# The first step of a blocked triangular inversion: one VectorE multiply becomes two GpSimd multiplies, and the matrix is read in place

**Trace summary.** The page is one execution under the profiler, slowest core; times in us unless marked ns, Lnnn a source line. Parts: engine busy times, 40 slices in busy tenths (PEclk is TensorE's granted clock), DMA queues, the critical chain, the costliest instruction groups (busy, mean ns, idle before and its releaser), DMA issues.

```text
span 3547.7 us, 68887 instructions
## 1 busy us (share of the span) xinstructions
PE 3418.8 (96%) x30164; PEld 3361.7 (95%) x30164; DVE 2243.1 (63%) x3639; ACT 1624.6 (46%) x2351; POOL 58.7 (2%) x78
## 2 busy tenths in 40 slices
PE   7999999999999999999999999988998999999997
PEld 7999999999999889899999999988998999999997
DVE  5655556556666777686666555686546876666555
ACT  5544444444445434364444444463443554444443
POOL 0000000000000000000000000001000000000000
PEclk9999999999999999999999999999998999999998
DMA  6554555554553323255555555542443555555663
GB/s 232 168 173 166 184 173 179 182 176 166 174 186 131 108 85 102 96 173 189 184 185 185 186 182 184 183 136 79 167 151 105 173 190 191 196 193 197 193 193 129
DMA packets 162782, 587.43 MB, mean 166 GB/s; under 512 B 18160, under 2 KB 18160, under 8 KB 162224
## 3 DMA queue, kind: packets, MB, share of 16 engines
q1 hardware_dynamic: 160848, 575.06, 48.5%
q0 software_dynamic: 1632, 7.96, 0.7%
HBM read 580.85 MB, written 2.10 MB: 164 GB/s over the span
## 4 chain that ended last, share of the span: by engine, by line
PE 53%; DVE 8%; ACT 1%; issue 0%; POOL 0%; ACTq 0%; DVEq 0%; POOLq 0%
PE bank L1997 16%; PE bank L1999 16%; PE bank L1998 16%; DVE pairs L2757 2%; DVE xs L2873 1%; PE bank L2179 1%; PE bank L2166 1%; DVE xs L2871 1%; DVE xr L2761 0%; PE bank L2012 0%; PE bank L2013 0%; PE bank L2014 0%; DVE xr L2841 0%; PE bank L2156 0%; DVE xs L2787 0%
## 5 line engine op out<-in xcount | busy, mean ns | idle before, releaser
L1997 PE MATMUL bank<-xr,pairs 128*128 128x256 f32 (+1 forms) x5920 | 1680.4, 284 | 45.1 <-DVE pairs L2757 29.4
L1998 PE MATMUL bank<-xr,pairs 128*128 128x256 f32 (+1 forms) x5920 | 1657.1, 280 | 0.0
L1999 PE MATMUL bank<-xr,pairs 128*128 128x256 f32 (+1 forms) x5920 | 1656.8, 280 | 0.0
L2432 ACT ACTIVATE pairs<-raw 128x1024 fp32r<-128x1024 f32 x1108 | 1144.4, 1042 | 1001.3 <-PE bank L1999 829.1
L2757 DVE TENSOR_TENSOR pairs<-raw,pairs 128x1024 fp32r<-128x1024 f32 x1108 | 1310.6, 1201 | 391.1 <-ACT pairs L2432 389.4
L1997 PEld LDWEIGHTS bank<-xr,pairs 128*128 128x128 f32 x5920 | 1123.2, 190 | 56.5 <-DVE pairs L2757 32.1
L1998 PEld LDWEIGHTS bank<-xr,pairs 128*128 128x128 f32 x5920 | 1127.5, 190 | 1.7
L1999 PEld LDWEIGHTS bank<-xr,pairs 128*128 128x128 f32 x5920 | 1121.6, 189 | 0.0
L1997 PE MATMUL bank<-parts,pairs 128*128 128x256 f32 x1792 | 501.4, 280 | 0.4 <-DVE parts L2761 0.4
L1999 PE MATMUL bank<-parts,pairs 128*128 128x256 f32 x1792 | 499.6, 279 | 0.0
L1998 PE MATMUL bank<-parts,pairs 128*128 128x256 f32 x1792 | 499.6, 279 | 0.0
(11 more groups left out here) (587 smaller groups left out, 3057.0 us busy)
## 6 DMA issues: line engine op xcount, KB each, us to landing
raw<-in_w_in SPq DMA_DIRECT2D x176, 512.0 KB, 4.9
raw<-in_gate SPq DMA_DIRECT2D x176, 512.0 KB, 5.8
raw<-in_val SPq DMA_DIRECT2D x176, 512.0 KB, 4.3
raw<-in_down SPq DMA_DIRECT2D x160, 512.0 KB, 4.4
raw<-in_l_w_in SPq DMA_DIRECT2D x146, 512.0 KB, 4.1
raw<-in_w_out SPq DMA_DIRECT2D x64, 512.0 KB, 4.6
raw<-in_l_w_out SPq DMA_DIRECT2D x64, 512.0 KB, 3.9
raw<-in_v_in SPq DMA_DIRECT2D x48, 512.0 KB, 4.9
```

The costliest lines, as they stand in the source:

```text
L1997: mm(o, wh[:, q, :], rh[:, k, :], start=begin and q == 0, stop=False)
L1998: mm(o, wh[:, q, :], rl[:, k, :], start=False, stop=False)
L1999: last = mm(o, wl[:, q, :], rh[:, k, :], start=False, stop=end and q == c - 1)
L2432: e.activation(pair_of(n)[0], v3(raw_of(n), widths[n] // slices[n]), ACT.Copy).then_inc(*hi_made(n))
```

**Starting point.**

| what | value |
|---|---|
| median of 3 runs | 3549.48 us (3528.69 to 3551.67) |
| the profiled execution: its time, its span | 3549.48 us, 3547.7 us |
| PE busy | 3418.8 us, 96% of the span |
| DVE busy | 2243.1 us, 63% |
| ACT busy | 1624.6 us, 46% |
| POOL busy | 58.7 us, 2%, 78 instructions |
| chain that ended last | PE 53%, DVE 8%, ACT 1%, POOL 0% |

**Computes.**

```python
def rwkv7_recurrence(r, w, k, v, a_vec, b_vec):        # 16 heads, 256 tokens
    def step(st, inp):
        r_t, w_t, k_t, v_t, a_t, b_t = inp
        sa = jnp.einsum('bhvk,bhk->bhv', st, a_t)
        st = st * w_t[:, :, None, :] + sa[..., None] * b_t[:, :, None, :] + v_t[..., None] * k_t[:, :, None, :]
        return st, jnp.einsum('bhvk,bhk->bhv', st, r_t)
...
def gated_delta_rule_chunked(q, k, v, g, beta):        # 8 heads, 256 tokens
...
    a_mat = jnp.where(strict, jnp.einsum('bnhid,bnhjd->bnhij', k_beta, k) * decay, 0.0)
    t_mat = a_mat + jnp.eye(CHUNK, dtype=jnp.float32)
    solve = lambda rhs: lax.linalg.triangular_solve(t_mat, rhs, left_side=True, lower=True, unit_diagonal=True)
    value = solve(v * beta[..., None])
    k_cum = solve(k_beta * jnp.exp(gc)[..., None])
```

**Patch.** GpSimd adds the identity to M in place instead of writing I + M into XT, and then makes the masked first level T64 itself, in two multiplies, one for each half of the partitions. VectorE is left with the transpose of T64 into X. TensorE reads I + M from M's own place. The mask of the first level becomes a block-diagonal 128 x 128 constant, so that each half reads its own columns; the buffer of constants grows by 64 columns.

```diff
-    [..., ("lvl1t", 64), ("ident2", 64), ("gmask", 256)],
+    [..., ("lvl1t", 128), ("ident2", 64), ("gmask", 256)],
...
-    put("lvl1t", np.tile(lv[0].T, (2, 1)))
+    put("lvl1t", np.block([[lv[0].T, 0 * lv[0]], [0 * lv[0], lv[0].T]]))
...
         def inv_p(j, n, bk):
...
-                        last = mm(p4[b, g, :], j.XT[b, g, 64:128], j.X[b, g, :], start=True, stop=True)
+                        last = mm(p4[b, g, :], j.MT[b, g, c], j.X[b, g, :], start=True, stop=True)
...
         def inv_x(j, n, bk):
...
-            w.wait_ge(*vec["inv_XT", j.id, n - 1])
+            w.wait_ge(*(vec["inv_XT", j.id, n - 1] if n > 1 else pool["inv_XT", j.id]))
...
         def inv_first(j):
-            w.wait_ge(*pool["inv_I", j.id])
+            w.wait_ge(*pool["inv_XT", j.id])
             w.on(j.inv_after)
-            e.tensor_tensor(j.T64, j.XT[:, :, 64:128], h4(C("lvl1t")), MUL).then_inc(*vec("inv_XT", j.id, 0))
-            w.wait_ge(*vec["inv_XT", j.id, 0])
             e.transpose(j.X, j.T64).then_inc(*vec("inv_X", j.id, 0))
...
         def inv_start(j):
...
             for b, c in HALVES:
-                last = e.tensor_tensor(j.XT[b, :, 64:128], j.MT[b, :, c], h4(C("ident2"))[b], ADD)
+                last = e.tensor_tensor(j.MT[b, :, c], j.MT[b, :, c], h4(C("ident2"))[b], ADD)
             last.then_inc(*pool("inv_I", j.id))
             w.wait_ge(*pool["inv_I", j.id])
+            for b, c in HALVES:
+                last = e.tensor_tensor(j.T64[b], j.MT[b, :, c], h4(C("lvl1t", c.start, c.stop))[b], MUL)
+            last.then_inc(*pool("inv_XT", j.id))
+            w.wait_ge(*pool["inv_XT", j.id])
```

More of the change, by code:

```diff
@@ L74 @@
     [("rot128", 128), ("cos", 256), ("sin", 256), ("dlb", 512), ("nam", 64)],
-    [("bones", 128), ("rot64", 128), ("causal", 256), ("lvl", 6 * 64), ("lvl1t", 64), ("ident2", 64), ("gmask", 256)],
+    [("bones", 128), ("rot64", 128), ("causal", 256), ("lvl", 6 * 64), ("lvl1t", 128), ("ident2", 64), ("gmask", 256)],
 ]
```

**Forecast.** The prediction took TensorE to bound the kernel: waits for the first X growing 5 to 10 us in all, with little back from VectorE's relieved 5 us, sum to about 6 us, giving 3555 us, range 3533 to 3570 us.

**After the run.** Run time went up by 0.53%.

| | before | after |
|---|---|---|
| median, lowest to highest, runs | 3525.6 us, 3518.41 to 3554.13, 20 | 3551.98 us, 3524.94 to 3574.21, 20 |
| span of the profiled execution | 3547.7 us | 3560.6 us |
| PE busy | 3418.8 us | 3426.6 us |
| POOL busy, instructions | 58.7 us, 78 | 78.2 us, 102 |

The ratio of the times is 1.0053, with a 95% interval of 1.0027 to 1.0079: the changed kernel is slower, by 0.0053 x 3525.6 = 19 us by this first comparison.

A forecast was written before the change was run, and what follows sets the result against it.

The forecast's parts named there:

- the chain grows by about 1.0 us in each inversion: Start of each inversion: two half-height GpSimd multiplies replace one VectorE multiply before the first X, 2 x 0.72 - 0.44 = 1.0 us.
- reading in place takes nothing off: GpSimd's additions before the first X: the same ones are made, only to another address, so no time is saved.
- the ten gaps: TensorE's idle 11.9 us ended by the first transpose: perhaps five to ten waits, each growing about 1.0 us, 5 to 10 in all.
- the forecast of 6 us: Whole kernel: the sum of the longer TensorE waits and the little that VectorE gives back, about 6 us slower.
- VectorE gives back little: All twelve inversions: VectorE is relieved of 12 x 0.44 = 5 us, but stands in its queue until GpSimd is through.
- The way to a slower end: GpSimd's 3.03 us "issue" gap with the new instructions in all twelve inversions: 48 us, 3597 us; slower by over 1%: chance 0.05.
- the forecast of 3555 us: Whole kernel: predicted time after the change, about 6 us slower, with chance 0.92 for within 1%.

**Why the prediction was right on the whole, and which steps missed.**

The main cause of the slowdown that belongs to the change is the longer chain to the first X. Two half-height multiplies on GpSimd now follow two half-height additions there. In the RWKV layer there are two bursts in which up to three inversions start close together and TensorE has no weight tiles left to work on; there it waits for the first X (the matrix that the first product needs) 8.0 us in all instead of 4.0 us, and behind most of these waits its granted clock falls. The stretch that holds both bursts takes 142.8 us instead of 135.4 us, 7.4 us more: 4.3 us of idle time and 3.1 us because the same products run at a mean clock of 0.96 instead of 0.99. A second trace of the changed kernel had 142.5 us. With the multiply put back on VectorE alone the stretch took 137.5 us, with the multiplies made twice 150.9 us, with one full-height multiply on GpSimd instead of two half-height ones 135.5 us.

The rest of the 19 us by which the means differ in the first comparison (ratio 1.0053) is not explained by that chain. In the feed-forward stretch after the bursts the same 5598 matmuls take 659.5 or 634.6 us at the full clock, in traces of the changed kernel alone, and the times of both kernels form two clusters some 25 us apart. In the first comparison 12 of 20 runs of the changed kernel lay in the upper cluster against 4 of 20 of the kernel before; in a second, later one, 4 of 12 against 11 of 23, and there the ratio was 0.9997. Like cluster against like, the changed kernel took 4 to 9 us more both times. What follows the feed-forward stretch, the gated-delta layer among it, took 1288.3 us in the trace of the kernel before and 1292.5 and 1291.0 us in two traces of the changed one. But it took 1287.0 and 1290.2 us in two more that differ from the changed kernel only by small matmuls in the RWKV bursts, so nothing there can be put down to the change.

Point by point:

- That the chain grows by about 1.0 us in each inversion was right. From the clearing of the buffer to the first product it went from 2.77 to 3.71 us in the job where the chain of waits shows it, and the four waits grew by 4.0 us.
- That reading in place takes nothing off is contradicted by no run. With the multiply back on VectorE and the matrix still read in place, the RWKV stretch stayed 2.1 us above that of the kernel before; VectorE makes two half-height operations there in place of one, and how much of the 2.1 us is that was not taken apart.
- That the ten gaps are five to ten distinct waits, which grow by 5 to 10 us in all, missed. Of the ten gaps four were before matmuls and six before weight loads, so there were four waits of the matmuls, three in the RWKV bursts and one in the gated-delta layer. The last did not grow; the three and a new fourth grew by 4.0 us together, below the low end of that term.
- What the prediction did not have is the clock. It took an added wait at its length alone; here three of the four waits of 1.9 to 2.1 us also left the clock at half behind them, and the lower clock is worth 3.1 us. With 12 small matmuls in each of the four waits and the same chain, the clock was 1.00 and the stretch took 138.8 us, 4.0 us less than with the change. The two misses stand against each other: 4.3 us of idle time and 3.1 us of clock make 7.4 us. That this is near the forecast of 6 us is luck.
- That VectorE gives back little, since it stands in its queue until GpSimd is through, was right. The idle time that GpSimd ended before VectorE's first step of an inversion (the multiply before, the transpose after) went from 4.8 to 12.4 us, and the 5 us of multiplies that it lost show nowhere in the span.
- The way to a slower end, with 3.03 us of "issue" for the new instructions in every inversion, did not happen. The gap stayed ahead of the clearing (3.60 us at the same place), and none came before the multiplies, which follow each other within 0.07 us.
- The base was poor. The first median before, 3549.48 us of three runs, lay in the upper cluster; 20 runs put it at 3525.6 us. So the forecast of 3555 us hit the 3551.98 us partly by luck: the time after, too, came mostly from the upper cluster, 12 runs of 20. By the medians of the first comparison the change costs 26 us, not 6; the 6 us are to be held against the 4 to 9 us of like clusters and the 7.4 us of the stretch.

**What to carry to other kernels.**

Before moving an operation to an idle engine, look not at how busy that engine is but at whether the operation stands on a chain that some engine already waits for; GpSimd was busy 2% of the span and still made the kernel slower. On GpSimd count operations and their columns, not partitions: two operations on 64 partitions cost twice what one on 128 does. And where two kernels differ by half a per cent, line up the traces at the same pieces of work before believing the ratio; the change was told here from one stretch of 140 us, while another, which the change doesn't touch, moved the total by 25 us between runs.

**What the runs showed of the hardware that was not expected.**

- The same stream of weight-tile matmuls runs at two steady paces at the full granted clock, one every 117.8 or 113.4 ns. In all but one of the traces one of them holds through the whole feed-forward stretch; with the single full-height multiply on GpSimd the stretch took 652.3 us, and the pace changed on the way. In that trace 20 us hold 172 and then 179 matmuls, and between them, at 2061 us, four matmuls of other lines stand in the stream; the pace is the slower one up to them and the quicker one behind them:

```profile
2040.00:2060.00 20.00, 20.00 (x172) 20.00 (x171) 8.18 (x8) 8.18 (x9) 0.00 (x0) 1.00 0.51 154
...
2080.00:2100.00 20.00, 20.00 (x179) 20.00 (x178) 12.46 (x16) 9.35 (x11) 0.00 (x0) 1.00 0.56 177
```

```profile
2061.23 0.59 PE L2026 MATMUL bank<-xs,con 128*128 128x256 f32 x2
2061.66 0.59 PE L2027 MATMUL bank<-xs,con 128*128 128x256 f32 x2
```

  The same four stand at this place in the other traces, whose pace did not change there. Nor does a whole run have one pace: in the last feed-forward stretch, from 2900 to 3400 us, all eight traces count 4410 or 4411 matmuls, 113.4 ns each, also those that were slow in the earlier one. So the pace belongs to a piece of the stream and not to a kernel or a run. What sets it stays open; it was not tried.
- Waits of about 2 us on TensorE can cost more than themselves: four of them, 4.0 us longer in all than before the change, brought the mean granted clock of a stretch of 140 us from 0.99 to 0.96, and filling them with 12 small matmuls each brought it to 1.00. The Trainium skill, TensorE: Matmul & The Clock Gate, "What's actually happening", says that the clock follows how busy TensorE has been recently; by that, the trace agrees. The length of a wait alone does not settle it: behind one of the four, of 1.9 us, the clock stayed at full, as it did behind four waits of 1.2 to 1.4 us with one full-height multiply on GpSimd, and in the kernel before it fell to half behind waits of 0.9 and 0.6 us.
- A GpSimd multiply of 256 columns takes 632 to 868 ns on 64 partitions and 637 to 868 ns on 128, by the means of the three buffers; the medians are 632 to 666 ns and 637 to 638 ns.
